# A two-layer model on eight cores: last-token values by small DMAs, and the window branch's bias and maximum in one VectorE instruction behind the scans

**Profile.** One profiled execution on the slowest core, in us unless ns is written; L12 is line 12 of the kernel. 1 busy time (PEld: TensorE's weight loads), 2 busy tenths in 40 slices (PEclk: granted clock), 3 DMA queues, 4 the chain that ended last, 5 costly groups with the idle time before them and its releaser, 6 DMA issues.

```text
span 1125.4 us, 16545 instructions; the slowest of 8 cores (1111.8 to 1125.4 us)
## 1 busy us (share of the span) xinstructions
PE 1034.5 (92%) x6755; PEld 891.7 (79%) x6755; DVE 627.9 (56%) x1164; ACT 349.0 (31%) x653; POOL 189.6 (17%) x283
## 2 busy tenths in 40 slices
PE   2799999999999987888799978999999899999997
PEld 2278999688998765666578774898898579999997
DVE  2844221356430668868895545999699641145531
ACT  3253322424432666775322233100001342010001
POOL 1000000000000528601400000088870000000000
PEclk9999999999998978999899988889988898888899
DMA  9845223132224000022500094360078102899930
GB/s 273 270 150 160 102 76 105 66 103 95 95 67 113 14 1 1 1 75 76 190 1 1 0 303 151 96 204 1 23 252 261 40 1 91 265 285 324 338 106 20
DMA packets 24864, 134.97 MB, mean 120 GB/s; under 512 B 4086, under 2 KB 5957, under 8 KB 19541
## 3 DMA queue, kind: packets, MB, share of 16 engines
q1 hardware_dynamic: 24277, 133.37, 36.6%
q0 software_dynamic: 224, 0.01, 0.2%
q10 hardware_dynamic: 288, 0.54, 0.1%
HBM read 131.80 MB, written 0.52 MB: 118 GB/s over the span
## 4 chain that ended last, share of the span: by engine, by line
PE 39%; DVE 9%; DMA 1%; ACT 1%; issue 1%; DVEq 0%; ACTq 0%
PE ps L1836 14%; PE ps L1625 7%; PE ps L2072 4%; PE ps L1975 3%; PE ps L1866 3%; DVE conv_T L2405 2%; PE ps L2046 2%; DVE conv_sums L2405 2%; DMA weight_ring<-in_up 1%; PE ps L1849 1%; DVE w_out_low L1687 1%; PE ps L2007 1%; PE ps L1913 1%; PE ps L2023 1%; PE ps L1882 1%; PE ps L1874 1%
## 5 line engine op out<-in xcount | busy, mean ns | idle before, releaser
L553 DVE TENSOR_TENSOR w_in_low<-w_in_ring,w_in_high 128x1024 fp32r<-128x1024 f32 (+2 forms) x52 | 61.4, 1186 | 160.2 <-ACT w_in_high L439 159.5
L360 PE MATMUL ps<-w_in_high,h_split 128*128 128x256 f32 x576 | 125.5, 286 | 0.0
L1836 PE MATMUL ps<-own_h_T,weight_ring 128*128 128x130 f32 (+1 forms) x704 | 98.0, 307 | 4.2 <-DVE own_h_T L2253 4.2
L1836 PEld LDWEIGHTS ps<-own_h_T,weight_ring 128*128 128x128 f32 x704 | 96.8, 211 | 6.1 <-DVE own_h_T L2253 4.5
L360 PEld LDWEIGHTS ps<-w_in_high,h_split 128*128 128x128 f32 x576 | 98.1, 194 | 0.1
L365 PE MATMUL ps<-h_split,w_in_high 128*128 128x512 f32 (+2 forms) x336 | 95.8, 392 | 1.6 <-DVE h_split L546 1.6
L439 ACT CAST w_in_high<-w_in_ring 128x1024 fp32r<-128x1024 f32 (+2 forms) x52 | 52.8, 1019 | 112.9 <-DMA w_in_ring<-in_w_in 112.7
L1836 PE MATMUL ps<-h_T,weight_ring 128*128 128x130 f32 x640 | 81.3, 296 | 0.2 <-DMA weight_ring<-in_up 0.2
L1836 PEld LDWEIGHTS ps<-h_T,weight_ring 128*128 128x128 f32 x640 | 81.0, 210 | 0.4 <-issue 0.4
L365 PEld LDWEIGHTS ps<-h_split,w_in_high 128*128 128x128 f32 (+2 forms) x336 | 61.0, 182 | 18.2 <-issue 2.0
L360 PE MATMUL ps<-w_in_low,h_split 128*128 128x256 f32 x192 | 55.0, 287 | 0.0
(11 more groups left out here) (432 smaller groups left out, 2141.2 us busy)
## 6 DMA issues: line engine op xcount, KB each, us to landing
weight_ring<-in_win SPq DMA_DIRECT2D x12, 2048.0 KB, 9.8
w_in_ring<-in_w_in SPq DMA_DIRECT2D x44, 512.0 KB, 5.6
weight_ring<-in_up SPq DMA_DIRECT2D x11, 2048.0 KB, 12.8
down_side<-in_down SPq DMA_DIRECT2D x10, 704.0 KB, 13.9
w_mod_shift_scale<-in_w_mod SPq DMA_DIRECT2D x3, 2048.0 KB, 24.0
weight_ring<-in_down SPq DMA_DIRECT2D x3, 1408.0 KB, 8.7
w_mod_gate<-in_w_mod SPq DMA_DIRECT2D x4, 1024.0 KB, 9.3
w_out_raw<-in_w_out SPq DMA_DIRECT2D x2, 2048.0 KB, 10.2
```

Source lines behind the costliest of these rows:

```text
L360: mm = nc.tensor.matmul(ps[:, b + i // 2, WIDE * (i % 2):WIDE * (i % 2 + 1)], h[:, k, P * i:P * (i + 1)], w, start=start, stop=stop)
L553: nc.vector.tensor_tensor(w_tile(w_parts_in[1], v, k0, k1), w_tile(w_ring, v, k0, k1), w_tile(w_parts_in[0], v, k0, k1).bitcast(F32), ALU. ...
L1836: mm = nc.tensor.matmul(ps[:, b + j // 2, width * (j % 2):width * (j % 2 + 1)], w[:, k, P * j:P * (j + 1)], x[:, k, first:first + width], ...
```

**Starting point.**

| | us |
|---|---|
| median of three runs | 1144.61 (1124.12 to 1148.58) |
| the profiled execution, its own time | 1127.17 |
| its span on the slowest core, core 0 | 1125.4 |
| cell stage, first products to the barrier | about 357 to 419 |
| attention stage, to the barrier | about 419 to 539 |

**Task.**

```python
# first layer, on x of 1024 tokens x 1024 channels
proj = (rmsnorm(x, g_pre) * (1 + scale) + shift) @ w_in
y_m = mlstm_branch(mu, mv, mi, mf, ...) * silu(mz)      # "cell" branch: 4 heads of 96, chunks
y_a = swa_branch(aq, ak, av, a_sinks) * silu(az)        # 6 heads of 64, window 128
y_s = stickbreak_branch(sq, sk, sv) * silu(sz)          # 4 heads of 64
x = x + gate * rmsnorm(concat([y_m, y_a, y_s]) @ w_out, g_post)
# second layer: conformer convolution, sparse attention over 256 selected keys, feed-forward

def swa_branch(q, k, v, sinks):                  # blocks of 128 queries, this and the last key block
    scores = einsum(qb, kk) * (A_DH ** -0.5)
    scores = where(valid, scores + alibi, -inf)
    probs = softmax(concatenate([scores, sink], -1))[..., :-1]
    return einsum(probs, vv)

def stickbreak_branch(q, k, v):
    z = einsum(qb, kh) * (S_DH ** -0.5)
    log_keep = where(strict, log_sigmoid(-z), 0)
    suffix = cumsum(log_keep, reverse=True) - log_keep
    a = where(strict, exp(log_sigmoid(z) + suffix), 0)
    return einsum(a, vh)
```

**Patch.** Three things change. The sixteen products that fetch `v_end`, and VectorE's copy of them, go; sixteen SBUF-to-SBUF DMAs, each of one row of 128 values into one column of 128 partitions, take their place at the end of the cell stage's list of loads. The window branch's bias, an addition over both units of a pair, and its maximum, a reduction over both, become one `tensor_tensor_reduce` for each unit and head: it adds scores and slopes, scales by minus one eighth, and keeps the minimum, begun with minus the sink; the exponential then takes scale -1, and the queries are no longer scaled by one eighth when they are stored. Last, VectorE's step changes its order: the first scan, then the window results, the second scan, and the bias and maximum at the end.

```diff
@@ -72,7 +72,7 @@
     rel = (P + q - np.arange(2 * P)[None, :]).astype(np.float32)
     band = (rel >= 0) & (rel < P)
     slopes = (2.0 ** (-8.0 * np.arange(1, AH + 1) / AH)).astype(np.float32)
-    alibi = np.stack([np.where(band, -sl * rel, NEG) for sl in np.concatenate([slopes[::2], slopes[1::2]])], 1).astype(np.float32)
+    alibi = np.stack([np.where(band, -AD ** 0.5 * sl * rel, NEG) for sl in np.concatenate([slopes[::2], slopes[1::2]])], 1).astype(np.float32)
     pos = np.arange(LP, dtype=np.float32)
     rope = []
     for half in (64, 32):
@@ -466,7 +466,7 @@
                         act.sem_inc(unit_free[v % 4], 1)
                     elif chunks[c][0][0] == "ak":
                         nc.scalar.copy(ak[:, 0, rows], ps[:, b, :]).then_inc(ak_ready, 1)
-                        nc.scalar.mul(aq[:, 0, rows], ps[:, b + 1, :], AD ** -0.5).then_inc(unit_free[v % 4], 1)
+                        nc.scalar.copy(aq[:, 0, rows], ps[:, b + 1, :]).then_inc(unit_free[v % 4], 1)
                     elif chunks[c][0][0] == "sz":
                         for g in range(2):
                             ins = nc.scalar.activation(gT_s[:, g, rows], ps[:, b + g, :], ACT.Silu)
@@ -476,7 +476,7 @@
                             act.wait_ge(hT_full, KT + TT // 2)
                         for g, (kind, j, _) in enumerate(chunks[c]):
                             ins = nc.scalar.mul(dict(aq=aq, sq=sq, sk=sk)[kind][:, j, rows], ps[:, b + g, :],
-                                                1.0 if kind == "sq" else SD ** -0.5)
+                                                SD ** -0.5 if kind == "sk" else 1.0)
                         ins.then_inc(unit_free[v % 4], 1)
                     else:
                         made = ps[:, b:b + 2, :].rearrange("p b (i n) -> p (b i) n", i=2)
@@ -716,7 +716,7 @@
         sq_m = at("h_sq", 6032, MD)
         dv = at("stick_value_steps", 7664, TT, SW)
         v_end = col[:, 276:292].rearrange("p (j t) -> p j t", t=TT)
-        dv_in, dv_ready, end_full, end_ready = sem("dv_in"), sem("dv_ready"), sem("end_full"), sem("end_ready")
+        dv_in, dv_ready, end_in = sem("dv_in"), sem("dv_ready"), sem("end_in")
         alibi = at("alibi", 6128, AH, 2 * P)
         sink = col[:, 328:334]
         hn_g = at("head_norm_g", 47664, MW)
@@ -743,6 +743,9 @@
                     sp.dma_start(sink[:, 3 * e:3 * e + 3], a["a_sinks"].rearrange("o (j e) -> o e j", e=2)[:, e, :]
                                  .to_broadcast([P, 3])).then_inc(sink_in, 16)
                 sp.dma_start(hn_g[:, :], a["m_norm_g"].to_broadcast([P, MW])).then_inc(hn_in, 16)
+                for j in range(2):
+                    for c in range(TT):
+                        sp.dma_start(v_end[:, j, c:c + 1], avsv[P - 1:P, c, P * (j + 1):P * (j + 2)]).then_inc(end_in, 16)
                 sp.wait_ge(skip_in, 16)
 
             @block.scalar
@@ -827,8 +830,6 @@
                     if c == 0:
                         return
                     pe.wait_ge(state_ready, c)
-                    if c == 1:
-                        pe.wait_ge(end_ready, 1)
                     if c >= 2:
                         pe.wait_ge(from_used, c - 1)
                     for h in range(MH):
@@ -844,11 +845,6 @@
                 pe.wait_ge(cu_ready, 1)
                 pe.wait_ge(prod_ready, 1)
                 key_transposes(0)
-                for j in range(2):
-                    for c in range(TT):
-                        mm = nc.tensor.matmul(ps[:, 7, MH * VA + TT * j + c:MH * VA + TT * j + c + 1],
-                                              avsv[:, c, P * (j + 1):P * (j + 2)], ident[:, P - 1:P], start=True, stop=True)
-                mm.then_inc(end_full, 1)
                 for n in range(MH):
                     queries(n)
                 pe.wait_ge(masks_b, 2)
@@ -946,8 +942,6 @@
                     dve.wait_ge(q_full, n + 1)
                     nc.vector.tensor_copy(q_m[:, n % MH, TH:T], ps[0:MD, Q_BANKS[n], :]).then_inc(q_late, 1)
 
-                dve.wait_ge(end_full, 1)
-                nc.vector.tensor_copy(v_end.rearrange("p j t -> p (j t)"), ps[:, 7, MH * VA:MH * VA + 2 * TT]).then_inc(end_ready, 1)
                 late_queries(MH)
                 late_queries(MH + 1)
                 decay_scores(0)
@@ -982,8 +976,9 @@
         st_z, st_tanh, st_mask, st_keep, st_keep_late, st_scan, st_pv, st_out = (
             sem(f"st_{n}") for n in ("z", "tanh", "mask", "keep", "keep_late", "scan", "pv", "out"))
         LATE_KEEP = NM // 2
-        swa_qk, swa_bias, swa_nmax, swa_exp, swa_pv, swa_out = (
-            sem(f"swa_{n}") for n in ("qk", "bias", "nmax", "exp", "pv", "out"))
+        swa_qk, swa_bias, swa_exp, swa_pv, swa_out = (
+            sem(f"swa_{n}") for n in ("qk", "bias", "exp", "pv", "out"))
+        nsink = col[:, 292:298]
         turn_full, turn_free, d_vec = sem("turn_full"), sem("turn_free"), sem("d_vec")
         pool_vec, rms_ready = sem("pool_vec"), sem("rms_ready")
 
@@ -1030,9 +1025,9 @@
             first, second = 2 * i % PAIRS, (2 * i + 1) % PAIRS
             return x[:, [first, second][0]:(second + 1 if second > first else None):second - first]
 
-        def alike(i):
-
-            return key_blocks(2 * i // PAIRS) == key_blocks((2 * i + 1) // PAIRS)
+        def sink_copied(i):
+
+            return 1 + (i + 1) + max(i - 3, 0)
 
         with nc.Block() as block:
             @block.sync
@@ -1094,7 +1089,7 @@
                         if before == "stick":
                             pe.wait_ge(st_tanh, m + 1)
                         else:
-                            pe.wait_ge(swa_bias, 2 * m + 2)
+                            pe.wait_ge(swa_bias, 4 * m + 4)
 
                 def stick_scores(u):
                     n, p = u // 2, u % 2
@@ -1217,14 +1212,15 @@
 
                 def swa_exps(m):
                     b0 = key_blocks(m // PAIRS)[0]
-                    act.wait_ge(swa_nmax, m + 1)
+                    act.wait_ge(swa_bias, 2 * m + 2)
+                    act.wait_ge(d_vec, sink_copied(m // 2))
                     if m >= 4:
                         act.wait_ge(turn_full, turn_of["swa", m - 4] + 1)
                     if m >= SLOTS_A:
                         act.wait_ge(swa_out, m - SLOTS_A + 1)
                     for e in range(2):
                         ins = nc.scalar.activation(probs[m % 4][:, e, P * b0:], sc[:, m // 2 % 2, m % 2, e, P * b0:], ACT.Exp,
-                                                   bias=nmax[:, m % SLOTS_A, e:e + 1], accum_out=esum[:, m % SLOTS_A, e:e + 1])
+                                                   scale=-1.0, bias=nmax[:, m % SLOTS_A, e:e + 1], accum_out=esum[:, m % SLOTS_A, e:e + 1])
                     ins.then_inc(swa_exp, 1)
 
                 def late_squares(c):
@@ -1279,31 +1275,19 @@
                                                    ALU.add, ALU.mult).then_inc(st_out, 1)
 
                 def swa_maxima(i):
-                    pair = swa_pair(i)
                     if i >= 2:
                         dve.wait_ge(swa_exp, 2 * (i - 1))
-                    nc.vector.tensor_copy(sc[:, i % 2, :, :, 2 * P], two_heads(sink.rearrange("p (e j) -> p j e", e=2), i)).then_inc(d_vec, 1)
-                    made = scores_of("swa", i).rearrange("p e (u k) -> p u e k", u=2)
-                    slopes = alibi[:, :, :].rearrange("p (e j) k -> p j e k", e=2)
-                    dve.wait_ge(swa_qk, 4 * (i + 1))
-                    if alike(i):
-                        lo = P * key_blocks(pair[0] // PAIRS)[0]
-                        nc.vector.tensor_tensor(sc[:, i % 2, :, :, lo:2 * P], made[:, :, :, lo:], two_heads(slopes, i)[:, :, :, lo:],
-                                                ALU.add).then_inc(swa_bias, 2)
-                    else:
-                        for m in pair:
-                            lo = P * key_blocks(m // PAIRS)[0]
-                            nc.vector.tensor_tensor(sc[:, i % 2, m % 2, :, lo:2 * P], made[:, m % 2, :, lo:], slopes[:, m % PAIRS, :, lo:],
-                                                    ALU.add).then_inc(swa_bias, 1)
-                    dve.wait_ge(d_vec, c.up())
-                    dve.wait_ge(swa_bias, 2 * (i + 1))
-                    if alike(i):
-                        slot = pair[0] % SLOTS_A
-                        nc.vector.tensor_reduce(nmax[:, slot:slot + 2, :], sc[:, i % 2, :, :, lo:], AX.X, ALU.max, negate=True).then_inc(swa_nmax, 2)
-                    else:
-                        for m in pair:
-                            nc.vector.tensor_reduce(nmax[:, m % SLOTS_A, :], sc[:, i % 2, m % 2, :, P * key_blocks(m // PAIRS)[0]:], AX.X, ALU.max,
-                                                    negate=True).then_inc(swa_nmax, 1)
+                    nc.vector.tensor_copy(sc[:, i % 2, :, :, 2 * P], two_heads(nsink.rearrange("p (e j) -> p j e", e=2), i)).then_inc(d_vec, 1)
+                    c.up()
+                    for m in swa_pair(i):
```

(20 more changed lines are left out.)

**Effect.** Run time went down by 1.0%.

Over 20 runs each the changed kernel takes 1118.6 us in the median and the kernel before 1140.33 us. In some executions of either kernel the cores of a die show a lower clock and take some per cent longer (in the profiled execution after, cores 2 and 3), and the ratio that counts, 0.990 with a 95% interval of 0.986 to 0.994, is of the executions without it. That makes the change about 11 us faster, 7 to 16.

What follows compares the result with a forecast made beforehand. Queries waiting on the sixteen products bound the cell stage's start; in the attention stage VectorE matched TensorE only early. Savings of 5.3 + 2 = 7.3 us from 1127.17 gave 1120 us, range 1111 to 1140.

Steps and rivals of the forecast that it cites:

- The cell term: Start of the cell stage: sixteen products ahead of the first query products hold up all later work; removing them saves 5.3 us.
- The DMAs cost nothing: Cell stage: the sixteen DMAs, even at 1 us each, are issued by about 380, first read after 419.
- VectorE's price: Attention stage: four fused reductions take about 1.7 us instead of 2.45 per pair, 9 us of VectorE's work over 12 steps.
- its worth: Attention stage: mostly off the path; 0.5 us saved in each of four or five early steps, 2 us in all.
- The rival: Attention stage: later score-bank release stalls TensorE 1 us or more in each of 12 steps; about 1143 us; slower: 0.04.
- The rival's other price: Attention stage, same slower case: fused reductions cost 0.6 us each and not 0.42, adding 9 us; slower: 0.04.

Runs made afterwards that it cites:

- VectorE's part alone: Changed kernel with the sixteen products and VectorE's copy back and the sixteen DMAs out: cell stage 52.38 us, attention stage 129.95, profiled execution 1123.27 us.
- padded: Changed kernel plus one unneeded VectorE reduction over 1536 columns in each of 12 steps with a bias: attention stage 128.05 us median, profiled execution 1111.82 us.

**Why the prediction was right, and which steps of it were not.**

**The total.** The forecast was 7.3 us less, 1120 us in a range of 1111 to 1140, and no change beyond 2%; measured were about 11 us less (ratio 0.990, 0.986 to 0.994) and 1118.6 us in the median. Direction and range held, but the split was wrong: 5.3 us from the cell stage and 2 from the attention stage had been expected, and it was 8.9 and 0 in the medians. That 7.3 comes near 8.9 is in part luck, since one term was too small and the other too large. The 2 us between 8.9 and 11 lie inside the interval of the ratio; no stage shows them.

**The main cause.** The gain is that of the sixteen products that fetched the last tokens' values, at the head of the cell stage. In their place DMAs run beside the stage. With that part of the change alone the cell stage fell from 52.41 to 43.45 us; with the rest of the change alone it stayed at 52.38.

**The cell term was mis-sized.** The step was that the path shortens by the time that the products take, 5.3 us, and that all behind them stays as it is. Both halves were too small. The 5.3 came from a row that showed only the later part of the products (26 passes, 5.69 us), and the forecast took a few of these for work that stays; the group on core 0 is 32 passes and 6.50 us from 357.02, and all of it goes. In the medians of the eight cores the stretch ahead of the first query product shrank by 5.7 us (6.12 to 0.37), and the stretch from there to the first stick scores, for which the forecast had nothing, by 3.2 (46.29 to 43.12). The reason for the second, and for part of the first, is that the products also pulled TensorE's clock down. Each has one moving column behind a full load of weights; under them the granted clock fell to 0.50 on core 0 and stayed there into the queries, whose eight passes took 5.79 us and not 3.60. With the same sixteen products 128 columns wide the clock stayed at 1.00, the products took 3.76 us, and the cell stage 47.01. So 5.4 us of the 8.9 were clock and 3.5 the products themselves. The cores on which the products themselves ran fast (3.7 us) lost as much behind them: from the first query to the first stick scores it was 46.25 to 46.42 us on all eight, and without the products 43.0 to 43.1 on five cores and 44.6 to 45.1 on three. The sign was there to be read before the run: a clock of 0.50 in the window from 360 to 365 us, and 5.79 us for the first eight query passes where the next eight, from 370.83 on, took 3.76. The Trainium skill, in "TensorE: Matmul & The Clock Gate", section "What's actually happening", says that a gate passes half or all of the clock's pulses by how busy TensorE has been of late; the two levels agree with this trace, which has 0.50 and 1.00 in these windows. The busy time of the profile's rows is no guide to the clock here: they show 5.00 us busy of 5 at a clock of 0.50.

**The DMAs cost nothing: right.** They were expected to be issued by about 380 and used after 419. All sixteen were issued from 365.38 on within 10.35 us, 0.65 us each, with 5.3 us from issue to landing in the median, and the attention stage began at 402.33; VectorE does not wait for them there. With the DMAs as the only change the cell stage took 43.45 us and the attention stage 130.27, beside 130.04 without them. (Before, the attention stage had begun at 409.63 and not at 419, the time that the forecast took for it; that changes nothing in the argument.)

**VectorE's price was right, its worth was not.** Bias and maximum took 1.22 and 1.23 us for a pair; the fused instructions start every 0.41 us, so four take 1.6 us (1.7 expected). Over the stage on core 0 both took 27.8 us before and the fused instructions 19.5 us, 8.3 us less where 9 had been expected, and the wait for scores ahead of the bias fell from 11.3 to 1.2 us, as forecast. The step that failed is that the early attention steps, where VectorE was as busy as TensorE, would each be 0.5 us shorter. The attention stage took 130.04 us before and 130.03 after, and 129.95 with VectorE's part alone; among cores with about the same clock 20 us into the stage VectorE's part was worth 0.3 to 0.4 us. What VectorE gained became idle time elsewhere: in front of the stick result, where it waits for TensorE's products, it rose from 16.1 to 32.7 us, and in front of the scans from 0.1 to 8.5 us. With 20.7 us of useless reductions added to VectorE the stage took 127.3 to 129.5 us, no longer than without. That VectorE was as busy as TensorE in a stretch did not make it the bound of the stage.

**What held the stage instead.** At its start it is GpSimd, as I read the waits. ScalarE's wait for GpSimd's mask in the fourth step, before, core 0:

```profile
429.86 0.72 ACT L1197 ACTIVATE stick_keep<-stick_keep,col 128x512 f32<-128x512 f32 x1 [4.74 <-POOL stick_keep L1054]
```

and after, core 0:

```profile
422.01 0.72 ACT L1192 ACTIVATE stick_keep<-stick_keep,col 128x512 f32<-128x512 f32 x1 [4.38 <-POOL stick_keep L1049]
```

GpSimd's power for the cell's norm (5.46 us) and its cell results stand ahead of that mask in its order. Counted from the first stick scores, this instruction ends after 20.95 us before and after 20.40 us with the change (430.58 less 409.63, and 422.73 less 402.33). From there to the stage's end it is 108.86 and 108.84 us. Behind the early steps TensorE is busy for 17.46 us of 20 (470 to 490 us before); the longest wait of its matmuls over the stage is for copies of ScalarE. That TensorE's round with ScalarE sets those 108.8 us is my reading of the rows, as is GpSimd's part; no run took their work away.

**The rival.** The later release of the score banks was to stall TensorE by 1 us a step. The stage did not grow, neither with VectorE's part alone nor with 1.73 us more ahead of each bias. In the trace after, core 0, TensorE's window scores wait for VectorE's release of the banks for 1.3 us in the whole stage, and with the added reductions for 3.7 us; before, no such wait of these matmuls shows. The rival's other price, 0.6 us for each fused instruction, was 0.41.

**To carry to other kernels.**

Before an instruction group is priced by its duration, look at the granted clock under it and behind it: here matmuls of one column behind full weight loads halved the clock for the work that followed, and cost more than their own time; a gather of single rows belongs on a DMA that has time to land, or in wide products. A busy engine is only worth relieving if it is waited for: compare its busy time with what ends the others' waits, and test it by adding work to it: a reduction in each step showed the slack here.

**What the runs showed of the hardware.**

Three things I had not expected.

One: the width of a product moved the clock and not its time. Sixteen products of 128 columns took 3.76 us on every core, sixteen of one column 3.72 to 6.50 us, by how far the clock fell under them.

Two: the start of the attention stage runs at the half clock as well, and how long differs from core to core and from kernel to kernel. Windows on core 0, ten us wide, at the first stick scores and 20 us behind them; the changed kernel:

```profile
402.30:412.30 10.00, 8.44 (x42) 5.51 (x42) 5.80 (x29) 9.80 (x38) 2.18 (x5) 0.50 0.01 2
...
422.30:432.30 10.00, 7.28 (x34) 5.76 (x35) 7.64 (x24) 6.92 (x18) 9.53 (x11) 0.66 0.00 0
```

and padded:

```profile
422.40:432.40 10.00, 6.50 (x52) 5.10 (x52) 9.45 (x26) 9.22 (x26) 9.53 (x9) 1.00 0.00 0
```

Behind 20 us the clock is 0.66 in one and 1.00 in the other. The padded kernel's cores fall in three groups by the clock of this window: 1.00 with a stage of 127.3 us (three cores), 0.83 with 128.0 to 128.1 (three), 0.66 with 129.5 (two). So more VectorE work came with up to 2 us less, by the clock. Which wait keeps the clock down stays open.

Three: a scan can slow down beside GpSimd. Timeline of the changed kernel, core 0:

```profile
429.19 1.00 POOL L1070 TENSOR_TENSOR h_m<-h_m,key_rows 128x384 f32<-128x384 f32 x1
...
429.53 1.47 DVE L1305 TENSOR_TENSOR_SCAN stick_products<-stick_keep,masks 128x384 f32<-128x384 f32 x1
...
430.27 1.53 POOL L1072 TENSOR_TENSOR gates<-gates,h_m 128x384 f32<-128x384 f32 x1
...
436.80 0.95 DVE L1305 TENSOR_TENSOR_SCAN stick_products<-stick_keep,masks 128x384 f32<-128x384 f32 x1
```

The same scan of 384 columns took 1.47 us beside GpSimd's products of two SBUF operands and 0.95 us nearly alone. GpSimd's second product took 1.53 us beside the scan, and 1.01 us elsewhere in this trace (at 425.88). The Trainium skill, in "SBUF — State Buffer", section "SBUF: two separate sides", says that a VectorE instruction with two SBUF inputs and a GpSimd instruction that reads SBUF take turns at a shared port; this agrees with the rows. It fits the fall of the scans' mean from 1590 to 1378 ns as well: on core 0, 16 of the 32 scans overlap a product of GpSimd by more than 0.3 us before the change, and 8 of 32 after. That the overlap is the cause of the lower mean is a reading of the traces; no run tested it.
